# One plain tile fewer in the first feed-forward, and the decode tile first in the final stores

### Which function is being tuned?

```python
def rms_norm(x, g):
    xf = x.astype(jnp.float32)
    y = xf * lax.rsqrt(jnp.mean(xf * xf, axis=-1, keepdims=True) + EPS)
    return (y * g.astype(jnp.float32)).astype(x.dtype)

def swiglu(x, w_gu, w_down):
    g, u = jnp.split(x @ w_gu, 2, axis=-1)
    return (jax.nn.silu(g) * u) @ w_down

def trunk_layer(x, ...):
    h = x + 0.5 * swiglu(rms_norm(x, w['g_ffn1']), w['w_ffn1_gu'], w['w_ffn1_down'])
    ...
    h = h + 0.5 * swiglu(rms_norm(h, w['g_ffn2']), w['w_ffn2_gu'], w['w_ffn2_down'])
    return h, ...

y_prompt = rms_norm(hp, g_final)   # 512 x 1024
y_sample = rms_norm(hs, g_final)   # 64 x 1024
```

### What was edited?

The first group of the first feed-forward has three plain tiles ahead of five units, where it had four and four. VectorE's sums of tokens and of weights are put earlier, in the two blocks fewer that are left for them, and two of the splits of tokens move behind the first sums of weights. In the end the decode tile takes its PSUM banks first and prompt tile 0 last; two of the prompt tiles are stored in halves, so that there are seven stores instead of five.

```diff
--- before.py
+++ after.py
@@ -218,7 +218,7 @@
         ROWS = dict(prompt=(1, 2, 4, 5), decode=(3, 6))
         EXPS = dict(prompt=(4, 8, 13, 17), decode=(9, 18))
         TURNS = dict(prompt=(1, 2, 3, 5), decode=(4, 6))
-        HK, PLAIN = KD // 2, {(1, 0): 4, (2, 0): 2, (1, 2): FGROUPS[2]}
+        HK, PLAIN = KD // 2, {(1, 0): 3, (2, 0): 2, (1, 2): FGROUPS[2]}
         xg = view(MM, 7168, HK, T)
         tok_h, tok_l = view(ARr, 0, HK, 4, TH), view(ARr, 8 * T, HK, 4, TH)
         tok_hf, tok_f = tok_h.bitcast(F32), view(AR, 8 * T, HK, 4, TH)
@@ -479,10 +479,14 @@
                 load_cache(n)
             for n in range(groups[W_O]["n0"] + 4, len(blocks)):
                 load(n)
-            for j, name, at in ((1, "yo_a", 1), (0, "yo_d", 1), (2, "yo_d", 2)):
+            e.wait_ge(S("yo_d"), 1)
+            e.wait_ge(S("yo_a"), 1)
+            e.dma_start(O["y_s"].rearrange("b t d -> (b t) d"), yo[0:TS, 4, :]).then_inc(y_out, 16)
+            for j, d0, d1, name, at in ((1, 0, D // 2, "yo_d", 2), (3, 0, D, "yo_a", 2), (1, D // 2, D, "yo_d", 3),
+                                        (2, 0, D, "yo_a", 3), (0, 0, D // 2, "yo_d", 4)):
                 e.wait_ge(S(name), at)
-                e.dma_start(O["y_p"][0, j * P:(j + 1) * P, :], yo[:, j, :]).then_inc(y_out, 16)
-            e.wait_ge(y_out, 16 * NT)
+                e.dma_start(O["y_p"][0, j * P:(j + 1) * P, d0:d1], yo[:, j, d0:d1]).then_inc(y_out, 16)
+            e.wait_ge(y_out, 16 * 7)
 
 
         @block.gpsimd
@@ -900,7 +904,7 @@
             dense(2, 0, KD, xh, xl, inside=(spread_roots, 0), ahead=True)
             dense(3, 1, KD, xh, xl)
             parameters_turn()
-            for n in range(4, 8):
+            for n in range(4, 6):
                 dense(n, n % 2, KD, xh, xl)
             seven_group(0)
             seven_group(1, within=s5_turn)
@@ -1406,7 +1410,7 @@
                 if i == 0:
                     e.wait_ge(ss, 4)
                     e.wait_ge(r_ready, 4)
-                turn_out(0, i, i + 1)
+                turn_out(4, i, i + 1)
                 turn_out(1, i, i + 1)
                 if i == 2:
                     e.wait_ge(ps_free, seq(len(blocks)) + 1)
@@ -1423,21 +1427,24 @@
             e.wait_ge(acc_ready, 8 * 3 + KD - 1)
             for j in range(NT):
                 mm(bank(1, 1, at=j), acc[:, j * P:(j + 1) * P], mean_d[:, 0:1], start=j == 0, stop=False, skip_group_check=True)
-            for j in (0, 1):
+            for j in (4, 1):
                 turn_out(j, KD - 2, KD - 1)
+            e.wait_ge(ps_free, seq(len(blocks)) + 2)
+            turn_out(3, 0, 2)
             e.wait_ge(sq_ready, 8 * 3 + KD)
             for j in range(NT):
                 w = min(P, T - j * P)
                 last = mm(bank(1, 1, at=j, rows=w), sq[:, 1, j * P:j * P + w], mean_d[:, 0:1], start=False, stop=True, skip_group_check=True)
             last.then_inc(ss, 1)
-            e.wait_ge(ps_free, seq(len(blocks)) + 2)
-            turn_out(3, 0, KD - 1)
-            for j in (0, 1, 3):
-                turn_out(j, KD - 1, KD).then_inc(S("y_tr"), 1)
+            turn_out(4, KD - 1, KD).then_inc(S("y_tr"), 1)
+            turn_out(1, KD - 1, KD).then_inc(S("y_tr"), 1)
+            turn_out(3, 2, KD).then_inc(S("y_tr"), 1)
             e.wait_ge(S("yst_ok"), 1)
             turn_out(2, KD // 2, KD).then_inc(S("y_tr"), 1)
             e.wait_ge(S("yo_d"), 1)
-            turn_out(4, 0, KD).then_inc(S("y_tr"), 1)
+            turn_out(0, 0, KD // 2).then_inc(S("y_tr"), 1)
+            e.wait_ge(S("yo_a"), 1)
+            turn_out(0, KD // 2, KD).then_inc(S("y_tr"), 1)
 
 
         @block.scalar
@@ -1649,16 +1656,12 @@
             conv(5)
             tokens_high(5)
             hidden(1, 3, 1, groups[0])
-            conv(6)
             tokens_high(6)
+            high_gate(0)
             hidden(2, 4, 0, groups[0])
-            conv(7)
             tokens_high(7)
+            high_sums(0)
             hidden(2, 5, 1, groups[0])
-            high_gate(0)
-            hidden(3, 6, 0, groups[0])
-            high_sums(0)
-            hidden(3, 7, 1, groups[0])
             e.wait_ge(S("t_lo"), HK)
             e.wait_ge(S("lam_mm"), 2)
             seven_group(0)
@@ -1933,16 +1936,15 @@
             e.wait_ge(ss, 5)
             e.activation(yst[:, 0, :], bank(1, NT), ACT.Sqrt, bias=eps[:]).then_inc(rt, 1)
             e.wait_ge(S("yst_ok"), 1)
-            for j, at in ((1, 2), (3, 3)):
+            e.wait_ge(S("y_tr"), 1)
+            e.activation(yo[0:TS, 4, D // 2:D], bank(YB[4] + 1, D // 2, rows=TS), ACT.Copy, scale=yst[0:TS, 0, 4:5]).then_inc(S("yo_a"), 1)
+            for j, at in ((3, 3), (2, 4)):
                 e.wait_ge(S("y_tr"), at)
                 e.activation(yo[:, j, :], bank(YB[j], D), ACT.Copy, scale=yst[:, 0, j:j + 1]).then_inc(S("yo_a"), 1)
-            e.wait_ge(S("y_tr"), 5)
-            e.activation(yo[0:TS, 4, D // 2:D], bank(YB[4] + 1, D // 2, rows=TS), ACT.Copy, scale=yst[0:TS, 0, 4:5]).then_inc(S("yo_a"), 1)
-            e.wait_ge(S("yo_a"), 2)
-            e.dma_start(O["y_p"][0, 3 * P:4 * P, :], yo[:, 3, :]).then_inc(y_out, 16)
-            e.wait_ge(S("yo_a"), 3)
-            e.wait_ge(S("yo_d"), 3)
-            e.dma_start(O["y_s"].rearrange("b t d -> (b t) d"), yo[0:TS, 4, :]).then_inc(y_out, 16)
+            e.wait_ge(S("y_tr"), 6)
+            e.activation(yo[:, 0, D // 2:D], bank(YB[0] + 1, D // 2), ACT.Copy, scale=yst[:, 0, 0:1]).then_inc(S("yo_a"), 1)
+            e.wait_ge(S("yo_a"), 4)
+            e.dma_start(O["y_p"][0, 0:P, D // 2:D], yo[:, 0, D // 2:D]).then_inc(y_out, 16)
             e.wait_ge(s5_out, 16 * 6)
             e.wait_ge(gla_out, 64)
 
@@ -2277,8 +2279,10 @@
                     conv(1)
             conv(2)
             rms(0)
-            for n in range(8):
-                if n == 7:
+            for n in range(6):
+                if n == 5:
+                    for k in (6, 7):
+                        tokens_low(k)
                     low_sums(0)
                 e.wait_ge(mm_done, seq(n) + 3)
                 hidden(n // 2, n, n % 2, groups[0])
@@ -2290,14 +2294,15 @@
                 elif n == 1:
                     for k in range(HK):
                         tokens_low(k)
-                elif n < 6:
+                elif n < 4:
                     tokens_low(n + 2)
                 plain_low(n // 2, n, n % 2, groups[0])
-                if 0 < n < 5:
+                if 0 < n < 4:
                     token_sums(n + 3)
                 if n == 3:
                     parameters_turned()
-                elif n == 6:
+                    token_sums(7)
+                elif n == 4:
                     for j in (S1, S2, S3, S4):
                         sum_of(j, 0)
             seven_group(0)
@@ -2708,11 +2713,11 @@
                 seven_group(i)
             e.wait_ge(rt, 5)
             inverse(yst[:, 0, :], bank(1, NT), yst[:, 1, :], "yst_ok")
-            for j, at in ((0, 1), (2, 4)):
+            e.wait_ge(S("y_tr"), 1)
+            mark(TSC(yo[0:TS, 4, 0:D // 2], bank(YB[4], D // 2, rows=TS), yst[0:TS, 0, 4:5], None, ALU.mult), "yo_d")
+            for j, half, at in ((1, 0, 2), (1, 1, 2), (0, 0, 5)):
                 e.wait_ge(S("y_tr"), at)
-                mark(TSC(yo[:, j, :], bank(YB[j], D), yst[:, 0, j:j + 1], None, ALU.mult), "yo_d")
-            e.wait_ge(S("y_tr"), 5)
-            mark(TSC(yo[0:TS, 4, 0:D // 2], bank(YB[4], D // 2, rows=TS), yst[0:TS, 0, 4:5], None, ALU.mult), "yo_d")
+                mark(TSC(yo[:, j, half * (D // 2):(half + 1) * (D // 2)], bank(YB[j] + half, D // 2), yst[:, 0, j:j + 1], None, ALU.mult), "yo_d")
 
 
 # ---- launch: one core; inputs and outputs as the reference has them ----
```

### Where does the old version spend its time?

How to read it: one execution, slowest core, us unless ns; L and a number is a source line. 1 busy time by engine, 2 the same in 40 slices (tenths; PEclk the granted TensorE clock), 3 DMA queues, 4 the chain that set the end, 5 groups by cost and what they waited for, 6 DMA issues and landing times.

```text
span 1287.8 us, 24300 instructions
## 1 busy us (share of the span) xinstructions
PE 1267.6 (98%) x10275; PEld 1228.9 (95%) x10275; DVE 859.8 (67%) x1056; ACT 527.1 (41%) x797; POOL 351.0 (27%) x409
## 2 busy tenths in 40 slices
PE   7999999999999999999999999999999999999997
PEld 6999999999999999999999997599999999999997
DVE  4886479847689736559565537478895489637952
ACT  6543145421223422574433314246453255414543
POOL 0026633267896201000002100032230133102321
PEclk9999999999999999999999999999999999999998
DMA  6223233363223432125333656322332323323221
GB/s 192 83 83 99 83 89 92 86 133 90 83 62 87 91 80 64 51 75 154 111 95 86 215 203 223 130 83 78 87 99 82 98 83 99 87 83 94 87 63 74
DMA packets 227148, 129.95 MB, mean 101 GB/s; under 512 B 22240, under 2 KB 221392, under 8 KB 227024
## 3 DMA queue, kind: packets, MB, share of 16 engines
q1 hardware_dynamic: 223168, 123.37, 33.6%
q10 hardware_dynamic: 3872, 5.04, 1.1%
HBM read 121.42 MB, written 5.78 MB: 99 GB/s over the span
## 4 chain that ended last, share of the span: by engine, by line
PE 89%; DVE 6%; ACT 2%; issue 1%; DMA 1%; SPq 0%; DVEq 0%; ACTq 0%
PE PS L724 86%; PE PS L1316 1%; DVE xl L2077 1%; DMA AR<-in_x_prompt 1%; DVE wl L1968 0%; DVE ARr L2072 0%; ACT wh L1454 0%; PE PS L1402 0%; PE PS L792 0%; ACT gua L1600 0%; DVE AR L2229 0%; DVE xl L2001 0%; DVE Hs L2384 0%; DVE PS L2056 0%; DVE PS L2059 0%
## 5 line engine op out<-in xcount | busy, mean ns | idle before, releaser
L1454 ACT ACTIVATE wh<-raw 128x1024 fp32r<-128x1024 f32 (+1 forms) x128 | 132.1, 1032 | 377.2 <-PE PS L724 377.1
L724 PE MATMUL PS<-yh,wh 128*128 128x288 f32 x960 | 206.4, 297 | 2.5 <-DVE wl L1968 1.3
L724 PE MATMUL PS<-yl,wh 128*128 128x288 f32 x960 | 205.1, 295 | 0.0
L724 PE MATMUL PS<-yh,wl 128*128 128x288 f32 x960 | 205.0, 295 | 0.0
L1968 DVE TENSOR_TENSOR wl<-raw,wh 128x1024 fp32r<-128x1024 f32 (+1 forms) x128 | 157.5, 1230 | 62.4 <-ACT wh L1454 61.1
L724 PE MATMUL PS<-xh,wh 128*128 128x288 f32 x768 | 171.2, 305 | 0.3 <-DVEq L2153 0.2
L724 PE MATMUL PS<-xh,ARr 128*128 128x288 f32 x768 | 169.5, 296 | 0.2
L724 PE MATMUL PS<-xh,wl 128*128 128x288 f32 x768 | 164.6, 296 | 0.0
L724 PE MATMUL PS<-xl,wh 128*128 128x288 f32 x768 | 164.3, 296 | 0.0
L724 PEld LDWEIGHTS PS<-yh,wh 128*128 128x128 f32 x960 | 154.1, 189 | 4.5 <-DVE wl L1968 1.8
L724 PEld LDWEIGHTS PS<-yh,wl 128*128 128x128 f32 x960 | 154.4, 189 | 0.0
(11 more groups left out here) (370 smaller groups left out, 2271.0 us busy)
## 6 DMA issues: line engine op xcount, KB each, us to landing
raw<-in_w_ffn_gu SPq DMA_DIRECT2D x88, 512.0 KB, 3.9
raw<-in_w_ffn_down SPq DMA_DIRECT2D x32, 512.0 KB, 4.0
raw<-in_w_in SPq DMA_DIRECT2D x16, 512.0 KB, 4.0
raw<-in_w_ckv SPq DMA_DIRECT2D x16, 512.0 KB, 4.0
raw<-in_w_ffn_down SPq DMA_DIRECT2D x16, 384.0 KB, 3.4
Hs<-in_cache_mem_k SPq DMA_DIRECT2D x6, 1024.0 KB, 6.4
raw<-in_w_out SPq DMA_DIRECT2D x8, 512.0 KB, 4.1
raw<-in_w_cq SPq DMA_DIRECT2D x8, 512.0 KB, 4.6
```

The costliest lines, as they stand in the source:

```text
L724: return e.matmul(out, lhsT, rhs, start=start, stop=stop, **kw)
L1454: e.activation(wh[:, n % 2, 0:K * P], raw[:, n % 4, 0:K * P], ACT.Copy).then_inc(w_hi, 1)
```

### What were the times without the change?

| | |
|---|---|
| time, median of 3 runs | 1290.76 us (1290.53 to 1291.48) |
| profiled execution: time, span | 1289.6 us, 1287.8 us |
| granted TensorE clock, mean | 0.997 |
| busy, share of the span | PE 98%, weight loads 95%, DVE 67%, ACT 41%, POOL 27% |
| chain that ended last | PE 89%, DVE 6%, ACT 2% |
| mean DMA rate | 101 GB/s |

### Did it help?

The edit hardly moved the run time (+0.49%).

The changed kernel takes 1297.24 us (1296.5 to 1298.68), 6.6 us more than the kernel before it in the same comparison, 1290.64 us: a ratio of 1.0049, 95% interval 1.0039 to 1.0059. It was forecast at 1291.3 us.

A forecast was written before the change was run, and what follows sets the result against it. TensorE, always with work, was taken as the bound, with VectorE close behind: -1.8 us work saved + 3.1 us stall - 0.7 us at the end = +0.6 us, 1291.3 us; from 1288.3 us without stall to 1295.7 us.

The forecast's parts named there:

- strongest way to slower: Early units: VectorE, waiting for ScalarE and loads, closes none of its idle time; TensorE stalls 7.4 us, time 1295.7 us.
- work saved: First feed-forward: a plain tile of 96 matmuls (12.9 us) exchanged for a unit of 84 (11.1 us), -1.8 us.
- waiting by TensorE: Early in the units: VectorE makes up 9.8 us of 12.9 us, so TensorE stalls some 3.1 us.
- the gain at the end: End: first scaled piece half as wide (0.65 us, not 1.30 us), last store issued somewhat earlier; 0.7 us gained.
- VectorE as the limit: First units: the gain needs VectorE to follow, which has hardly any room; its schedule already touches TensorE's in the second unit.
- 9.8 of the 12.9 us: First unit starts 12.9 us earlier; VectorE's 5.5 us of dropped work plus closed idle time make 9.8 us of it.
- 4.3 us: VectorE's closable idle time: 2.1 us ahead of scaling, 1.5 us ahead of the sums' split, 0.7 us estimated smaller gaps.
- 5.5 us: VectorE ahead of the units: loses two conversions of 1.23 us and four passes of about 0.75 us.
- the same 2.1 us: VectorE's idle time ahead of the scaling passes, counted as closable: 2.1 us.

The follow-up runs named there:

- both reliefs: Changed kernel with VectorE's token sums in one pass, their low parts and unit 0's first weight split copied by ScalarE: 1290.76 us, ratio 0.9996 to the kernel before.

### Why was the prediction wrong?

The measured time was 1297.24 us against a forecast of 1291.3 us, called no change: slower by 0.5%, and beyond even the 1295.7 us that the prediction named as its strongest way to slower. It added up -1.8 us of work saved, +3.1 us of waiting by TensorE and -0.7 us at the end. In the traces these are -1.8, +5.2 and 0 us, and a term that the prediction did not have, the lower clock behind the wait, is +2.5 us: 5.9 us, where the kernel took 6.6 us more (5.0 to 7.6 us by the interval). The steps that failed are the size of the wait, the clock put at nothing, and the gain at the end.

**The main cause.** With one plain tile fewer, TensorE reaches the first seven-product unit 12.8 us earlier, but VectorE has not yet split the sums of weights that the unit's second product reads. TensorE stood for 5.17 us, and after that stand the granted clock was at its lower level (1.2 GHz), so that the next 24 matmuls took 5.64 us instead of 3.17 us. From a point ahead of all that changed (the spread of the norm's roots, at 31.29 us before and 32.54 us after) to the first update of h that makes 5.17 + 2.47 - 1.8 = 5.8 us; the two traces differ by 5.96 us there. When VectorE was relieved of some 5.3 us of work and a GpSimd pass beside it was taken away, both terms vanished together, and the same stretch took 89.91 us instead of 97.02 us, 1.15 us under the kernel before.

**The work saved: right.** A plain tile of 96 matmuls gave way to a unit of 84, worth 1.8 us. With both reliefs the exchange gave 1.15 us in that stretch; of the rest, 0.3 us was lost ahead of the unit's second product, and the remainder in tenths behind it.

**VectorE as the limit: right in kind, short in size.** The prediction said that VectorE could come forward by 9.8 of the 12.9 us, and TensorE would stand for 3.1 us. VectorE's first sum of weights for the second unit started at 68.66 us instead of 74.67 us. With the 1.25 us taken out by which this execution started later, VectorE came forward by 7.3 us. Up to the split that TensorE waits for, it closed 3.9 us of idle time, where the prediction counted 4.3 us, but its busy time fell by 3.4 us only, where it counted 5.5 us. The missing 2.5 us are thus mostly one pass: the third of a chunk's token sums took 2.53 us instead of 0.52 us, since a GpSimd pass lay beside it from 55.74 to 58.29 us. With that GpSimd pass replaced by a copy on ScalarE, VectorE's pass took 0.52 us, TensorE's wait was 3.25 us, almost the 3.1 us forecast, and the kernel took 1294.87 us. So the sum of VectorE's work was nearly right, and what it left out was that moving work forward also moves it against another engine. In the kernel before, the GpSimd pass ran from 61.97 to 65.00 us, and VectorE was idle from 62.8 to 64.8 us, the same 2.1 us that the prediction counted as free to close: with no idle time left on VectorE, the pass fell beside its work. The price could have been read from the trace before, where one split took 2.69 us in the first unit, beside a GpSimd pass, and 0.69 us in the second (GpSimd's and VectorE's timelines before):

```profile
76.48 2.40 POOL L664 TENSOR_TENSOR ARr<-raw,ARr 128x1024 fp32r<-128x1024 f32 x1
```

```profile
76.74 2.69 DVE L2077 TENSOR_TENSOR xl<-AR,xh 128x512 fp32r<-128x512 f32 x1
...
84.55 0.69 DVE L2077 TENSOR_TENSOR xl<-AR,xh 128x512 fp32r<-128x512 f32 x1 [0.66 <-ACT xh L1513]
```

The Trainium skill, page "SBUF — State Buffer", section "Who interferes with whom", says that a VectorE instruction with two SBUF inputs contends with a GpSimd instruction that reads SBUF, and that the one that is not first blocks fully. The traces agree in the price: 2.53 us instead of 0.52 us for this pass, and 2.48 us instead of 0.70 us for a sum of weights when, with VectorE relieved, that was the one beside the GpSimd pass.

**The clock: left out.** The prediction priced a wait at its own length. Each of the three traces in which TensorE stood here, for 2.0, 3.2 and 5.2 us, shows the lower clock behind the stand, and the 24 matmuls that follow took 4.77, 5.89 and 5.64 us instead of 3.17 us. With 36 matmuls of no use put into the wait the clock stayed at 1.0, the 24 matmuls took 3.24 us, and the stretch up to the first update of h was 2.1 us shorter, although the unit's second product started no sooner; the time of that kernel, 1296.33 us, spread too widely (1295.14 to 1301.31 us) to show it by itself. The Trainium skill, page "TensorE: Matmul & The Clock Gate", section "What's actually happening", says that the chip sets the clock by how busy the array has been; the run with the wait filled agrees, with a granted clock of 1.00 where it was 0.59.

**The end: forecast 0.7 us, measured nothing.** The prediction took it that the first scaled piece is half as wide, and supposed that the last store would be issued earlier too. The first store was issued 1.0 us earlier, counted from the last update of h, but the last issue was over 0.7 us later, since SyncE issues six stores, five of them over 3.88 us, where it issued three in 1.62 us. The transfers began earlier, at 160 to 193 GB/s, and reached 414 GB/s only two microseconds after. With the new end alone the kernel took 1291.01 us, a ratio of 1.0005 (0.9996 to 1.0014), and the stretch behind the last update was 13.7 us against 13.6 us before. That SyncE's queue is what holds the stores back, rather than the pieces becoming ready, was read from the rows and not tried; the rows also show SyncE waiting 0.8 us for VectorE's pieces.

**The other side.** The strongest way to slower was told as VectorE closing none of its idle time, a stall of 7.4 us and 1295.7 us. The time ended on that side by another way: VectorE did close 3.9 us of idle time, and the overlap and the clock took back more than that. That 5.2 + 2.5 us comes near the 7.4 us told there is chance.

### What carries over to other kernels?

When work is taken away from the busiest engine, add up what the engine behind it must do before the new deadline, and lay that list beside what every other engine does in those microseconds: here a GpSimd pass that had cost nothing in VectorE's idle time cost 2.0 us as soon as VectorE had none. Price a new wait of TensorE at its length plus what the clock may take behind it: here 5.2 us of wait brought 2.5 us more, and even 2.0 us brought 1.6 us (4.77 instead of 3.17 us for 24 matmuls). Here two stores more in smaller pieces were worth nothing: the first came sooner and the last one did not.

### What did the runs show of the hardware that had not been expected?

- The same 48 matmuls of a down projection's block took 6.24 us in some executions and 6.40 us in others, for all blocks of a group but the last two. Before the change the first down projection ran at 6.24 us a block and the first of the second feed-forward at 6.40 us; after it was the other way round, and with the split copied by ScalarE both ran at 6.40 us, although TensorE's matmuls there are in each case the same. That is 1.0 to 1.3 us a group, as much as the gain of 1.15 us read above, and it is not the clock at that time, which was granted at 1.00 in all of them. In the seven traces the pace of the first down projection goes with the wait ahead of it: 6.40 us a block in the three in which the clock had fallen in the first unit, 6.24 us in the four in which it had not, with four units or with five. Whether the one brings the other was not tried.
- The start varied by 1.5 us between the executions (the spread of the roots began between 31.29 and 32.77 us), in code that is the same in all.
- The wait that VectorE and GpSimd impose on each other seems to go both ways: the GpSimd pass is recorded with 3.03 us in the kernel before, where a VectorE pass of 0.75 us, recorded as starting 0.04 us behind it, was not held up, and with 2.41 us where it held VectorE up instead. The profile's spans on GpSimd are rough, so which of the two was first there is not to be read from them.
